# Turning the keys of five tiles on VectorE instead of TensorE

## The chip, the cores and the metric

The kernel runs on the 8 cores of one Trainium2 chip; every core runs the same program on its own share of the work, and no core waits for another inside it. The metric is the device time in microseconds of the slowest core. In the texts PE is TensorE's matmul, PEld its weight load, DVE is VectorE, ACT is ScalarE, POOL is GpSimd, SP is SyncE, which issues the DMAs.

## The reference, cut to what matters

One inference step of a mixing layer over 1024 prompt frames and 64 new frames of a running stream, all in fp32:

```
h = rmsnorm(x, norm_g);  proj = h @ w_in
q, k, v, g_a, f_pre, cb, cc, ch, g_c = split(proj)
k = rmsnorm(k per head of 64, k_g)          # q likewise
logf = log_sigmoid(f_pre + b_f);  c = cumsum(logf)
att  = softmax(q.k * 64**-0.5 + c_t - c_s, causal) @ v
u = cc * ch;  y = causal 3-tap convolution of u;  z = cb * y
out = x + concat[rmsnorm(att) * silu(g_a), rmsnorm(z) * silu(g_c)] @ w_out
```

It returns out, the normed k, v, logf and the last two rows of u. There are 8 heads of 64, so a frame's key has 512 values. What the change touches is the step from k as projected (frames on the partitions, 512 key values along the row) to the form that the scores need (key values on the partitions, frames along the row).

## The kernel before, in words

Each core owns 128 prompt frames and 10 of the new ones, but needs the keys and values of all frames. So it projects eight tiles of 128 frames (p = 0 to 7; tile 0 holds the new frames on most cores, tile 7 the core's own ones) with the columns k, v and f of the weights, and only its own frames with the other columns, which come as 24 weight blocks of 512 KB.

fp32 operands of the tile products are split in two parts, high and low, and each product is three matmuls. A tile's 1032 columns are cut in three chunks (0 and 1 hold the keys and a part of v, chunk 2 the rest of v and f); a chunk is 8 steps of 3 matmuls (`chunk_whole`, lines 1158 to 1160). Between the chunks PE multiplies one weight block of its own frames (`own`, line 1199, 16 recorded matmuls). Tiles 0 and 1 are projected together at the start; then one pass of the loop for each of the tiles 2 to 6 is, on PE: chunk 0, block b, the turning of a tile's keys (`turn_k`, lines 1180 to 1190), chunk 1, block b + 1, chunk 2, block b + 2. Pass 2 turns tiles 0 and 1, pass p turns tile p - 1 after that. Tile 7 follows in the order chunk 2, block 17, the turning of tile 6, a sum for the norm of z (line 1266), chunk 0, block 18, chunk 1, the sums of logf (lines 1275 and 1276), blocks 19 and 20, the turning of tile 7, blocks 21 to 23. Then come the scores, softmax, weighted sums and the output product.

All order is written out by hand: each engine runs its own list, and semaphores hold it where data or a buffer isn't ready. The chain for a tile's keys is:

- ACT squares chunks 0 and 1 (`square_a`, `square_b`), DVE sums the squares (`k_sum`, line 845), ACT takes the root (`k_root`), DVE scales the keys into `kn` (`k_norm`, lines 852 to 858; `kn` has two buffers, by p % 2).
- `turn_k` transposes the four 128x128 parts of `kn` on PE into PSUM bank 5 and raises `k_turned`.
- ACT copies the high part from the bank into `kt` (`kt_high`, line 613), DVE writes what is left (`kt_low`, line 874). `kt_low` frees bank 5 for the next tile.

The rest of a pass on DVE is `x_low` (line 823, the low part of the x tile after next), `take_block` for the three blocks (lines 885 to 906; it frees the bank of a block), `tok` (two small instructions) and, in pass 4, `q_norm` (lines 919 to 927). ACT has beside `kt_high` the matching `x_high`, the squares, `tok` and the evictions of v and f (`take_vf`, lines 602 and 603), which raise `vf_taken`.

After `vf_taken` of tile 7 DVE and ACT work out logf for all tiles: DVE lines 995 to 997 raise `f_step`, ACT takes Exp and Ln (lines 687 and 689, each with a table load), then `kt_high` of tile 6 and the root for z (line 692); DVE follows with `kt_low` of tile 6, the norm of z and lines 1007 to 1015, the last of which raises `lf_made`. PE waits for `lf_made` ahead of line 1275.

SP's list holds every load. `load_x` of the tile after next waits for `x_low`, since the raw tile has one buffer; a block is loaded when the seventh block before it has been used. The residual for the output (`y_out`, line 512) comes late in the list, after the keys of the core have been stored.

Of the kernel before, what the change touches and what calls it, by code (L numbers as in the profile page):

```python
# [17 lines left out]
F32 = mybir.dt.float32  # L18
# [4 lines left out]
P = 128  # L23
# [6 lines left out]
CJ = CD // P  # L30
# [38 lines left out]
HALVES = [(slice(0, HD), slice(HD, P)), (slice(HD, P), slice(0, HD))]  # L69
WARM = 21  # L70
QUAD = 32
MASKS = P + NS + P
K_NEW_IN = 6
RAW = 3
# [4 lines left out]
def build(nc, x_tiles, x_rows, x_own, w_kvf, w_blocks, small, squares, masks, cached_kt, cached_v,  # L79
          cached_lf, y_t, k_own, v_own, lf_own, k_new, v_new, lf_new, last_u):  # L80
    ctx = ExitStack()
    with ctx:
        LIMIT = 229368

        def region(first, end=LIMIT):
            spot = [first]

            def put(name, shape, dt):
                size = 2 if dt == BF16 else 4
                for n in shape[1:]:  # L90
                    size *= n
                t = nc.alloc_sbuf_tensor_at(name, shape, dt, offset=spot[0])
                spot[0] += (size + 31) // 32 * 32
                assert spot[0] <= end, (name, spot[0], end)
                return t
            return put, spot

        put, spot = region(16512)
# [73 lines left out]
        kn = put("kn", [P, 2, AD], F32)  # L172
# [12 lines left out]
        put, spot = region(first)  # L185
# [11 lines left out]
        put, spot = region(first)  # L197
# [20 lines left out]
        put, spot = region(x_at + KD * 2 * P * 4)  # L218
        ckt_at = spot[0]
        ckt = put("ckt", [P, CJ, PAST], F32)  # L220
        kd_a = region(ckt_at, spot[0])[0]("kd_a", [P, 4, SEQ], F32R)
        kd_b = region(first, first + PB * AD * 4)[0]("kd_b", [P, 2, SEQ], F32R)
        y_out = put("y_out", [P, NOUT, YC], F32)


        put, _ = region(sums_at, sums_end)
# [2 lines left out]
        ps = ctx.enter_context(nc.psum_tensor("ps", [P, 8, 512], F32))  # L229
# [39 lines left out]
        k_taken = sem("k_taken")  # L269
        vf_taken = sem("vf_taken")  # L270
        k_turned = sem("k_turned")
        kt_high_made = sem("kt_high_made")
        kt_low_made = sem("kt_low_made")
# [61 lines left out]
        LAST = NT - 1  # L335
# [32 lines left out]
        def block_used(b):  # L368
# [3 lines left out]
            branch, m = OUT_ITEMS[b - NOWN]  # L372
            return (out_z_made if branch == "z" else out_a_made), 2 * m + 2

        def own_cols(kind):

            return slice(0, OC) if kind in "Ch" else slice(HALO, HALO + YC)
# [30 lines left out]
        def _(sp):  # L408
# [23 lines left out]
            def load_block(b):  # L432
                i = slot(b)
                if b >= SLOTS:
                    sp.wait_ge(*block_used(b - SLOTS))
                elif i < RAW:
                    sp.wait_ge(w_low_made, KD)
                elif i == RAW:
                    sp.wait_ge(w_low_made, RAW + 1)
                elif i == RAW + 1:  # L440
                    sp.wait_ge(w_low_made, RAW + 1)
                    sp.wait_ge(x_low_made, 2)
                elif i > RAW + 1:
                    sp.wait_ge(own_normed, 1)
                sp.dma_start(block(b), w_blocks[b]).then_inc(block_loaded[i], 16)
# [63 lines left out]
            sp.wait_ge(vf_taken, NT)  # L509
            sp.dma_start(v_own, v_sb[:, OWN, :]).then_inc(v_stored, 16)  # L510
            load_block(NOWN + 3)
            sp.dma_start(y_out[:, :, :], x_own[:, :, HALO:HALO + YC]).then_inc(residual_loaded, 16)
            sp.wait_ge(u_kept, 2 * CJ)
            sp.dma_start(last_u, u_last[:, :, :]).then_inc(u_stored, 16)
# [26 lines left out]
        def _(act):  # L541
# [63 lines left out]
            def kt_high(p):  # L605
                t = TILES[p]
                act.wait_ge(k_turned, p + 1)
                bank = ps[:, 5, :].rearrange("p (j n) -> p j n", j=CJ)
                if p == 0:

                    act.activation(kt_new[:, :, :], bank[:, :, 0:NS], ACT.Copy, scale=gk[:, :])
                for odd, (r, _) in enumerate(HALVES):
                    ins = act.copy(kt[r, odd:NH:2, t * P:(t + 1) * P], bank[r])  # L613
                ins.then_inc(kt_high_made, 1)
# [34 lines left out]
            for p in range(2, LAST):  # L649
# [22 lines left out]
                if p == 5:  # L672

                    act.wait_ge(q_scaled, 1)
                    for odd, (r, other) in enumerate(HALVES):
                        for to in (r, other):
                            ins = act.copy(qp_hi[to, odd:NH:2, :], q_f[r, :, 0:P])
# [132 lines left out]
        def _(dve):  # L810
# [36 lines left out]
            def k_norm(p):  # L847

                t = TILES[p]
                heads = lambda a: a.rearrange("p (h d) -> p h d", d=HD)  # L850
                dve.wait_ge(k_rooted, p + 1)
                link(dve.reciprocal(k_inv[:, t, :], k_rms[:, t, :]))
                if p >= 2:
                    dve.wait_ge(k_turned, p - 1)
                na = K_A // HD
                for c, (h0, h1) in enumerate(((0, na), (na, NH))):
                    src = ps[:, chunk_bank(p, c), 0:(h1 - h0) * HD]
                    dve.tensor_tensor(heads(kn[:, p % 2, h0 * HD:h1 * HD]), heads(src),
                                      k_inv[:, t, h0:h1].unsqueeze(2).to_broadcast([P, h1 - h0, HD]), ALU.mult).then_inc(k_taken, 1)
                if t in (0, OWN):  # L860

                    dve.wait_ge(k_taken, 2 * p + 2)
                    out = k_out if t == OWN else k_fresh
                    r = P if t == OWN else NS
                    dve.tensor_tensor(heads(out[:, :]), heads(kn[0:r, p % 2, :]),
                                      gk_row[0:r, :].unsqueeze(1).to_broadcast([r, NH, HD]), ALU.mult).then_inc(k_gained, 1)

            def kt_low(p):
                t = TILES[p]
                dve.wait_ge(kt_high_made, p + 1)  # L870
                bank = ps[:, 5, :].rearrange("p (j n) -> p j n", j=CJ)
                cols = slice(t * P, (t + 1) * P)
                for odd, (r, other) in enumerate(HALVES):
                    ins = dve.tensor_tensor(kt[other, odd:NH:2, cols], bank[r], kt[r, odd:NH:2, cols].bitcast(F32), ALU.subtract)  # L874
                ins.then_inc(kt_low_made, 1)
# [88 lines left out]
            for p in range(2, LAST):  # L964
                b = OWN_AT[p][0]
                if p == 2:
                    kt_low(0)
                    take_block(b)
                    x_low(3)
                    k_sum(p)  # L970
                    take_block(b + 1)
                    kt_low(1)
                else:
                    x_low(p + 1)
                    if p == 6:
                        dve.wait_ge(q_high_made, 1)
                        dve.wait_ge(pads_made, 7)
                        for odd, (r, _) in enumerate(HALVES):
                            dve.tensor_tensor(qp_lo[r, odd:NH:2, :], q_f[r, :, 0:P], qp_hi[r, odd:NH:2, :].bitcast(F32), ALU.subtract)
                        for odd, (_, other) in enumerate(HALVES):  # L980
                            first_of = sel_s[0:HD, QUAD + odd * QS:P:QUAD].bitcast(F32)
                            ins = dve.tensor_copy(qp_lo[other, 2 + odd:NH:2, :], first_of.unsqueeze(2).to_broadcast([HD, CJ - 1, P]))
                        ins.then_inc(q_ready, 1)
                    take_block(b)
                    kt_low(p - 1)
                    k_sum(p)
                    take_block(b + 1)
                k_norm(p)
                tok(p + 1)
                if p == 4:  # L990
                    q_norm()
                take_block(b + 2)

            dve.wait_ge(vf_taken, NT)
            link(dve.tensor_tensor(fx[:, :, :], fx[:, :, :], b_bc[:, :].unsqueeze(1).to_broadcast([P, NT, NH]), ALU.add))
# [26 lines left out]
            n = NB * NH  # L1022
# [16 lines left out]
            for half in range(2):  # L1039
                first_of = sel_s[:, half * QS:half * QS + 1].bitcast(F32)  # L1040
                ins = dve.tensor_copy(sel[:, half, :], first_of.to_broadcast([P, P]))
# [114 lines left out]
        def _(pe):  # L1156
# [23 lines left out]
            def turn_k(p):  # L1180
                if p == 0:

                    pe.wait_ge(vf_taken, 2)
                    pe.wait_ge(consts_loaded, 32)
                else:
                    pe.wait_ge(kt_low_made, p)
                pe.wait_ge(k_taken, 2 * p + 2)
                for j in range(CJ):
                    m = pe.transpose(ps[:, 5, j * P:(j + 1) * P], kn[:, p % 2, j * P:(j + 1) * P], ident)  # L1189
                m.then_inc(k_turned, 1)  # L1190
# [49 lines left out]
            for p in range(2, LAST):  # L1240
                b = OWN_AT[p][0]
                pe.wait_ge(x_low_made, p + 1)
                chunk_whole(p, 0)
                own(b)
                if p == 4:

                    pe.wait_ge(q_squared, 1)
                    pe.wait_ge(pads_made, 7)
                    for n in range(2):
                        pe.matmul(ps[:, 6 + n, 0:2 * YC], head_ones[:, :], q_sq[:, 2 * n:2 * n + 2, :].rearrange("p j n -> p (j n)"),  # L1250
                                  start=True, stop=True).then_inc(q_summed, 1)
                turn_k(0 if p == 2 else p - 1)
                chunk_whole(p, 1)
                own(b + 1)
                if p == 2:
                    turn_k(1)
                chunk_whole(p, 2)
                own(b + 2)
# [1 line left out]
            pe.wait_ge(x_low_made, NT)  # L1260
            chunk_whole(LAST, 2)
            own(17)
            turn_k(LAST - 1)

            pe.wait_ge(z_folded, CJ - 1)
            pe.matmul(ps[:, 7, 0:YC], ones_f[:, :], z_sq[:, 0, :], start=True, stop=True).then_inc(z_summed, 1)
# [315 lines left out]
```

## Time and profile before

| | us |
|---|---|
| median of 3 runs | 211.66 (210.87 to 212.23) |
| the profiled execution, its own time | 210.67 |
| its span on the slowest core (core 3) | 208.7 |
| the spans of the 8 cores | 206.3 to 208.7 |
| PE busy | 200.5 |
| DVE busy | 115.0 |
| ACT busy | 89.3 |
| POOL busy | 19.0 |

All times inside the profile are counted from the start of the span of the profiled core. The time outside the span is 210.67 - 208.7 = 1.97 us. Matmul records overlap, since PE is pipelined: the chain of waits shows how far PE moves on with each piece, and its figures are the ones to add up; the mean duration of one matmul is not.

### The profile page before, as it was taken

Reading aid. Unit: us, or ns where it says so; the run is one execution under the profiler, and the core shown is the slowest. Engines: PE = TensorE matmul, PEld = TensorE weight load, DVE = VectorE, ACT = ScalarE, POOL = GpSimd, SP = SyncE. Lnnn points to the kernel's source line nnn. Section 1 sums busy time; section 2 is a strip of 40 time slices with the busy share of each in tenths; the row PEclk is TensorE's granted clock in tenths of the full one; section 3 lists DMA queues with packets and bytes.
Section 4 is the critical chain, followed back from the end, with each engine's and each line's share of the span. In section 5 each row is a group of like instructions: output and inputs, shape, how many; then the busy total and the mean of one; then the engine's idle time right before and its main releaser. Section 6 shows DMA issues by size and latency. Waiting matters only on the chain.

```text
span 208.7 us, 3863 instructions; the slowest of 8 cores (206.3 to 208.7 us)
## 1 busy us (share of the span) xinstructions
PE 200.5 (96%) x1539; PEld 191.1 (92%) x1539; DVE 115.0 (55%) x276; ACT 89.3 (43%) x168; POOL 19.0 (9%) x34
## 2 busy tenths in 40 slices
PE   8689999999999999999999999999999799999994
PEld 8589999999999999999999999999976668889993
DVE  0278549616527224695623840156856779885442
ACT  2375727465513334430437242671238363633400
POOL 3000600000000000000000002003007030001033
PEclk9969999999999999999999999999999999999999
DMA  5999896999994545055462230993998888120003
GB/s 83 273 338 309 274 310 138 315 274 332 306 357 166 203 113 190 1 203 143 159 200 104 101 105 0 245 357 108 292 305 266 182 261 193 24 80 0 3 0 110
DMA packets 13394, 38.72 MB, mean 186 GB/s; under 512 B 1888, under 2 KB 4064, under 8 KB 13248
## 3 DMA queue, kind: packets, MB, share of 16 engines
q1 hardware_dynamic: 13376, 38.47, 59.7%
q8 instruction: 12, 0.20, 0.4%
q14 instruction: 6, 0.05, 0.1%
HBM read 35.14 MB, written 1.37 MB: 175 GB/s over the span
## 4 chain that ended last, share of the span: by engine, by line
PE 89%; DVE 3%; DMA 3%; issue 1%; ACT 1%; SPq 0%; POOLq 0%; ACTq 0%
PE ps L1199 22%; PE ps L1158 15%; PE ps L1160 15%; PE ps L1159 15%; PE ps L1411 7%; PE ps L1396 4%; DMA xr<-in_x_tiles 3%; PE ps L1358 3%; PE ps L1189 2%; PE ps L1339 1%; DVE neg_max L1061 1%; PE ps L1287 1%; PE ps L1344 1%; PE ps L1302 1%; DVE prob L1068 1%
## 5 line engine op out<-in xcount | busy, mean ns | idle before, releaser
L1158 PE MATMUL ps<-w_hi,xh 128*128 128x320 f32 (+1 forms) x192 | 64.0, 333 | 2.6 <-DVE xh L828 2.0
L1160 PE MATMUL ps<-w_hi,xh 128*128 128x320 f32 (+1 forms) x192 | 62.0, 323 | 0.0
L1159 PE MATMUL ps<-w_lo,xh 128*128 128x320 f32 (+1 forms) x192 | 62.0, 323 | 0.0
L1158 PEld LDWEIGHTS ps<-w_hi,xh 128*128 128x128 f32 x192 | 36.7, 191 | 3.0 <-DVE w_lo L833 3.0
L1159 PEld LDWEIGHTS ps<-w_lo,xh 128*128 128x128 f32 x192 | 36.7, 191 | 0.0
L1160 PEld LDWEIGHTS ps<-w_hi,xh 128*128 128x128 f32 x192 | 36.6, 191 | 0.0
L1199 PE MATMUL ps<-ho,ring 128*128 128x138 f32 (+1 forms) x240 | 30.4, 281 | 0.0
L1199 PEld LDWEIGHTS ps<-ho,ring 128*128 128x128 f32 x240 | 29.7, 189 | 0.0
L1199 PE MATMUL ps<-ho,w_raw 128*128 128x138 f32 (+1 forms) x144 | 18.5, 281 | 0.0
L1199 PEld LDWEIGHTS ps<-ho,w_raw 128*128 128x128 f32 x144 | 18.0, 189 | 0.0
L833 DVE SCALAR_TENSOR_TENSOR w_lo<-w_raw,small_f,w_hi 128x1032 fp32r<-128x1032 f32 (+2 forms) x9 | 11.0, 1235 | 12.3 <-ACT w_hi L556 12.3
L874 DVE TENSOR_TENSOR kt<-ps,kt 64x512 fp32r<-64x512 f32 x16 | 11.0, 688 | 7.4 <-ACT kt L613 7.1
L716 ACT ACTIVATE prob<-ps,neg_max 128x1024 f32<-128x1024 f32 x8 | 8.9, 1118 | 14.2 <-DVE neg_max L1061 14.2
L613 ACT CAST kt<-ps 64x512 fp32r<-64x512 f32 x16 | 9.3, 579 | 10.2 <-PE ps L1189 10.1
L556 ACT ACTIVATE w_hi<-w_raw,small_f 128x1032 fp32r<-128x1032 f32 (+2 forms) x9 | 9.6, 1064 | 9.2 <-DMA w_raw<-in_w_kvf 9.0
L602 ACT ACTIVATE v_sb<-ps,x_inv 128x384 f32<-128x384 f32 x8 | 4.6, 577 | 19.9 <-PE ps L1160 19.9
L823 DVE TENSOR_TENSOR xh<-xr,xh 128x1024 fp32r<-128x1024 f32 (+1 forms) x8 | 9.3, 1158 | 4.2 <-ACT xh L548 4.1
L791 POOL TENSOR_TENSOR z_sq<-z_sq 128x138 f32<-128x138 f32 x3 | 1.3, 446 | 102.8 <-ACT z_sq L682 102.5
L1061 DVE TENSOR_REDUCE neg_max<-ps 128x1 f32<-128x1024 f32 x8 | 9.8, 1219 | 0.4 <-PE ps L1346 0.4
L563 ACT ACTIVATE xt<-xt 128x1024 f32<-128x1024 f32 x8 | 8.4, 1047 | 2.7 <-DMA xt<-in_x_rows 2.7
L548 ACT CAST xh<-xr 128x1024 fp32r<-128x1024 f32 (+1 forms) x8 | 8.0, 994 | 2.9 <-DMA xr<-in_x_tiles 2.9
L1358 PE MATMUL ps<-squares_f,prob 128*128 128x128 f32 x64 | 8.5, 275 | 0.4 <-DVE prob L1068 0.4
(188 smaller groups left out, 268.3 us busy)
## 6 DMA issues: line engine op xcount, KB each, us to landing
ring<-in_w_blocks SPq DMA_DIRECT2D x20, 512.0 KB, 5.5
w_raw<-in_w_blocks SPq DMA_DIRECT2D x12, 512.0 KB, 5.5
w_raw<-in_w_kvf SPq DMA_DIRECT2D x8, 516.0 KB, 10.1
xt<-in_x_rows SPq DMA_DIRECT2D x8, 512.0 KB, 4.6
xr<-in_x_tiles SPq DMA_DIRECT2D x6, 512.0 KB, 5.8
ckt<-in_cached_kt SPq DMA_DIRECT2D x2, 1024.0 KB, 10.0
cv<-in_cached_v SPq DMA_DIRECT2D x1, 2048.0 KB, 11.7
kd_a<-kt SPq DMA_DIRECT2D x4, 256.0 KB, 3.4
```

The costliest lines, as they stand in the source:

```text
L556: act.activation(w_hi[:, k, c0:c1], w_raws[k % RAWS][:, c0:c1], ACT.Copy, scale=gx[:, k:k + 1]).then_inc(w_high_made if c1 == KVF else w_f ...
L613: ins = act.copy(kt[r, odd:NH:2, t * P:(t + 1) * P], bank[r])
L823: dve.tensor_tensor(v[:, ks, 1, :], x_raw(p)[:, ks, :], v[:, ks, 0, :].bitcast(F32), ALU.subtract).then_inc(x_low_made, 1)
L833: dve.scalar_tensor_tensor(out=w_lo[:, k, c0:c1], in0=w_raws[k % RAWS][:, c0:c1], scalar=gx[:, k:k + 1], in1=w_hi[:, k, c0:c1].bitcast(F32 ...
L874: ins = dve.tensor_tensor(kt[other, odd:NH:2, cols], bank[r], kt[r, odd:NH:2, cols].bitcast(F32), ALU.subtract)
L1061: dve.tensor_reduce(neg_max[:, i:i + 1], ps[:, s:s + 2, :].rearrange("p b n -> p (b n)"), AX, ALU.max, negate=True).then_inc(max_made, 1)
L1158: pe.matmul(out, a_hi, b_hi_, start=first, stop=False)
L1159: pe.matmul(out, a_hi, b_lo_, start=False, stop=False)
L1160: return pe.matmul(out, a_lo, b_hi_, start=False, stop=last)
L1199: m = pe.matmul(out, w[:, k, :], ho[:, k, cols], start=k == 0, stop=k == KD - 1)
L1358: m = pe.transpose(ps[:, 5 + g, n * P:(n + 1) * P], prob[:, i % 2, b * P:(b + 1) * P], ident)
L1411: m = pe.matmul(ps[:, bank, 0:YC], w[:, n % 2, k, :], src[:, k, :], start=k == 0, stop=k == CJ - 1)
```

## The change: what it does, and the diff

For the tiles 2 to 6 the turning leaves PE. DVE does it at the end of pass p, after the last `take_block` of the pass: 16 transposes, each of 32 partitions by 4 x 32 values (the same 32x32 place in each of the four 128x128 parts), from `kn` into a new buffer `k_side` in SBUF. `kt_high` and `kt_low` read `k_side` for these tiles and bank 5 for tiles 0, 1 and 7. `k_side` lies where `y_out` lies later, so the load of the residual gets a wait for `kt_low` of tile 6.

```diff
+Q32 = 32
...
+        y_at = spot[0]
         y_out = put("y_out", [P, NOUT, YC], F32)
+        k_side = region(y_at, spot[0])[0]("k_side", [P, CJ, P], F32)
...
+        def turned_keys(p):
+            return ps[:, 5, :].rearrange("p (j n) -> p j n", j=CJ) if p < 2 or p == LAST else k_side[:, :, :]
...
             load_block(NOWN + 3)
+            sp.wait_ge(kt_low_made, LAST)
             sp.dma_start(y_out[:, :, :], x_own[:, :, HALO:HALO + YC]).then_inc(residual_loaded, 16)
...
             def kt_high(p):
-                bank = ps[:, 5, :].rearrange("p (j n) -> p j n", j=CJ)
+                bank = turned_keys(p)
...
             def k_norm(p):
-                if p >= 2:
+                if p in (2, 3):
                     dve.wait_ge(k_turned, p - 1)
...
+            def k_turn(p):
+                dve.wait_ge(k_taken, 2 * p + 2)
+                if p:
+                    dve.wait_ge(kt_low_made, p)
+                keys = kn[:, p % 2, :].rearrange("p (j n) -> p j n", j=CJ)
+                for i in range(0, P, Q32):
+                    for d in range(0, P, Q32):
+                        ins = dve.transpose(k_side[d:d + Q32, :, i:i + Q32], keys[i:i + Q32, :, d:d + Q32])
+                ins.then_inc(k_turned, 1)
...
             def kt_low(p):
-                bank = ps[:, 5, :].rearrange("p (j n) -> p j n", j=CJ)
+                bank = turned_keys(p)
...
                 take_block(b + 2)
+                k_turn(p)
...
-                turn_k(0 if p == 2 else p - 1)
+                if p == 2:
+                    turn_k(0)
                 chunk_whole(p, 1)
...
             own(17)
-            turn_k(LAST - 1)
```

## Rows read from the trace of the kernel before

**Rows 1.** The page, part 1: busy time, share of the span, instructions.

```profile
PE 200.5 (96%) x1539; PEld 191.1 (92%) x1539; DVE 115.0 (55%) x276; ACT 89.3 (43%) x168; POOL 19.0 (9%) x34
```

**Rows 2.** The page, part 4: the chain that ended last, by engine and line.

```profile
PE ps L1199 22%; PE ps L1158 15%; PE ps L1160 15%; PE ps L1159 15%; PE ps L1411 7%; PE ps L1396 4%; DMA xr<-in_x_tiles 3%; PE ps L1358 3%; PE ps L1189 2%; PE ps L1339 1%; DVE neg_max L1061 1%; PE ps L1287 1%; PE ps L1344 1%; PE ps L1302 1%; DVE prob L1068 1%
```

**Rows 3.** Waits of PE alone: us in total, times, longest; first and third.

```profile
PE ps L1158 <- DVE xh L828: 2.0, 1, 2.0
...
PE ps L1376 <- DVE pt_s L1100: 0.7, 1, 0.7
```

**Rows 4.** Chain in order of time, pass 3: start us, us, what.

```profile
62.54 0.44 PE ps L1189 x4
62.98 0.15 PE ps L1158
```

**Rows 5.** DVE's groups by shape: count, busy us, mean ns of one, idle before.

```profile
L874 DVE TENSOR_TENSOR kt<-ps,kt 64x512 fp32r<-64x512 f32 x16 | 11.0, 688 | 7.4 <-ACT kt L613 7.1
...
L919 DVE RECIPROCAL scratch<-scratch 128x552 f32<-128x552 f32 x1 | 3.6, 3584 | 0.0
...
L1089 DVE TENSOR_TENSOR y_out<-ps,y_out 128x138 f32<-128x138 f32 x8 | 2.3, 294 | 0.9 <-PE ps L1411 0.9
...
L1041 DVE CAST sel<-sel_s 128x128 fp32r<-128x128 f32 x2 | 0.4, 223 | 0.0
...
L1150 DVE TENSOR_TENSOR y_out<-y_out,y_sum 128x138 f32<-128x138 f32 x1 | 0.3, 303 | 0.0
```

**Rows 6.** DVE's timeline, pass 5: start us, us, [idle before, releaser].

```profile
95.07 0.30 DVE L887 COPY c_sb<-ps 128x142 f32<-128x142 f32 x1
...
98.60 0.44 DVE L891 TENSOR_TENSOR u_sb<-ps,c_sb 128x130 f32<-128x130 f32 x3 [1.97 <-PE ps L1199]
...
102.92 0.69 DVE L845 TENSOR_REDUCE k_ss<-k_sq 128x8 f32<-128x512 f32 x1 [1.00 <-ACT k_sq L584]
104.44 0.29 DVE L904 TENSOR_TENSOR z<-ps,y_cv 128x128 f32<-128x128 f32 x1 [0.83 <-PE ps L1199]
...
105.08 0.76 DVE L858 TENSOR_TENSOR kn<-ps,k_inv 128x320 f32<-128x320 f32 x2
```

**Rows 7.** Chain in order of time, last block of pass 5.

```profile
108.68 1.94 PE ps L1199 x16
```

**Rows 8.** DVE's timeline from the end of pass 6 to `lf_made`.

```profile
128.14 0.30 DVE L885 COPY gc<-ps 128x138 f32<-128x138 f32 x1 [4.65 <-PE ps L1199]
133.21 0.23 DVE L995 TENSOR_TENSOR fx<-fx,small_f 128x64 f32<-128x64 f32 x1 [4.76 <-ACT fx L603]
...
133.70 0.23 DVE L997 TENSOR_TENSOR f<-fx,f 128x64 f32<-128x64 f32 x1
...
143.09 0.15 DVE L1015 SCALAR_TENSOR_TENSOR lf<-fx,f 64x8 f32<-64x8 f32 x1
```

**Rows 9.** ACT's timeline in the same stretch.

```profile
133.19 1.28 ACT L687 ACT_TABLE_LOAD   x1
134.49 0.26 ACT L687 ACTIVATE f<-f 128x64 f32<-128x64 f32 x1
```

**Rows 10.** PEld's timeline at the sums of logf.

```profile
143.59 0.33 PEld L1275 LDWEIGHTS ps<-lf,squares_f 128*128 128x128 f32 x2
```

**Rows 11.** ACT's groups by shape: count, busy us, mean ns of one.

```profile
L613 ACT CAST kt<-ps 64x512 fp32r<-64x512 f32 x16 | 9.3, 579 | 10.2 <-PE ps L1189 10.1
...
L677 ACT CAST qp_hi<-scratch 64x512 fp32r<-64x512 f32 x4 | 2.5, 616 | 0.0
```

**Rows 12.** SP's queue in order of time: start us, us, transfer.

```profile
96.66 0.33 SPq L414 DMA_DIRECT2D xr<-in_x_tiles  x1
98.59 0.33 SPq L445 DMA_DIRECT2D w_raw<-in_w_blocks  x1
...
148.74 1.19 SPq L512 DMA_DIRECT2D y_out<-in_x_own  x1
```

**Rows 13.** The page, part 6: count, KB each, median us to landing.

```profile
xr<-in_x_tiles SPq DMA_DIRECT2D x6, 512.0 KB, 5.8
```

## The prediction, made before the change was run

> **What bounds the kernel now.** I read the page's busy times first: PE is at work for 96% of the span, DVE for 55%, ACT for 43% [rows 1]. Since an average says nothing of a single stretch, the chain of waits came next: its shares lie on PE's own lines, the tile products and the blocks first, and the turning of keys, line 1189, holds 2% of it [rows 2]. Then PE's waits: the largest lies in the first 12 us and the next ones in the attention, of which the largest is 0.7 us [rows 3]. Between them, through the passes 2 to 6 and tile 7, PE waits for nothing. In that stretch each piece of work taken from PE brings the end nearer by its own length, as long as what PE waits for comes no later than PE does. So two things have to be read: what the piece is worth on PE, and how much time the engines that get it have to spare.
>
> **Taken from PE.** One turning moves the chain on from 62.54 to 62.98, four transposes in 0.44 us [rows 4]. The other turnings in the chain are of the same length; no gap stands before or after. Five of eight go: 5 x 0.44 = 2.2 us. Nothing else on PE changes.
>
> **Added on DVE.** 16 instructions per tile, 80 in all, each 128 values on each of 32 partitions, SBUF to SBUF. No row shows a transpose on DVE, so its price is bounded. Below stands the 128x128 copy between SBUF tiles, 0.223 us; above, the costliest row per value, the reciprocal, 3584 / 552 = 6.5 ns a value, 0.83 us for 128 [both rows 5]. I take the price of an instruction that handles one value after the other: 0.303 us for 138 values and 0.688 for 512 [rows 5] give 1.03 ns a value above a fixed 0.16 us, so 0.29 us for 128. It is nearest because a transpose computes nothing and moves each value once. Do neighbours overlap? Line 874 changes the partitions it reads and writes from one instruction to the next, and its 16 take 11.0 us, 0.688 each [rows 5]: no overlap, and the transposes change theirs every time too. With a gap of about 0.01 us an instruction comes to 0.30 us, a tile to 4.8 us; by the bounds 3.6 to 13.3 us.
>
> The Trainium skill (VectorE: DVE Perf Modes, The three transpose paths) gives 311 ns for a 128x128 bf16 pass in 32x32 blocks on VectorE, and its Rules for kernel authors send a full 128x128 transpose to TensorE where PSUM will do as its target. By 311 ns a tile would be an estimated 5.0 us, and the sum below would come out the same; that rule of the Trainium skill speaks for the second rival.
>
> **Is it hidden in the passes?** The tightest is pass 5, since q_norm at the end of pass 4 makes DVE late: take_block ends at 95.37, and the turning of tile 4 goes in there [rows 6]. Behind it stand x_low, the next take_block, kt_low, k_sum and k_norm, which PE's chunk 0 of tile 6 needs. Between 95.37 and the end of k_norm at 105.84 DVE idles 1.97 + 1.00 + 0.83 = 3.8 us [rows 6]. PE reaches that chunk at 108.68 + 1.94 = 110.62 [rows 7], 0.44 earlier against DVE after the change, so 4.3 us more are free: 8.1 us of cover for 4.8, or 0.51 us per instruction. The other passes have more idle time on DVE and start on time.
>
> Queued behind the later x_low on SP: the load of the next x tile leaves at 96.66 now and at about 101 after, and the block load behind it, at 98.59, with it [rows 12]. An x tile lands 5.8 us after its issue [rows 13], so by 107; the tile it is for starts on PE a whole pass after 110.62, and the block is used in that pass. Cost: nothing. The new wait ahead of the residual's load: that load leaves at 148.74 [rows 12], and kt_low of tile 6 is over before lf_made at 143.24 [rows 8]. Cost: nothing.
>
> **Is it hidden behind tile 7?** The turning of tile 6 follows a take_block that ends at 128.44, and DVE then idles until 133.21 for ACT's fx [rows 8]: 4.77 us of cover. Line 997 ends at 133.93, but ACT, busy with a table load from 133.19, starts Exp at 134.49 [rows 8, 9]: 0.56 more. Cover 5.33 us, 0.333 per instruction, for 4.8 us. It fits, by half a microsecond, and this is the place that decides.
>
> **A small wait that appears.** The chain from vf_taken of tile 7 over Exp, Ln, kt_high, the root and DVE to lf_made doesn't get shorter, but PE's way beside it loses the 0.44 of tile 6's turning. lf_made comes at 143.24, PE's weight load for the sums at 143.59 [rows 8, 10]: 0.35 of slack. kt_high stands in that chain and reads SBUF in place of PSUM: 0.616 against 0.579 us [rows 11], two of them, 0.07 more. For kt_low the two reads differ by 0.303 - 0.294 = 0.01 us [rows 5]. So PE waits about 0.44 + 0.09 - 0.35 = 0.18, with the way of the signal 0.2 us. Bounds: 0 and 0.5.
>
> **The sum**: -2.2 + 0.2 = -2.0 us. The profiled span goes from 208.7 to 206.7, its time from 210.67 to 208.7. That execution is 1.0 us below the median of the runs shown; against the median 211.66 I forecast 209.7 us, 0.94% less. From the sums of logf to the end, each load and each wait hangs on steps that move up with PE.
>
> **Rivals.**
> 1. *The turning outlasts its cover at tile 7.* For: the price comes from no transpose and the cover is only 11% above it. Against: only a second step per value brings it there. At two steps, 0.16 + 2 x 0.132 = 0.42 us, or 0.43 with the gap, a tile takes 6.9 us; f1 and so lf_made come 6.9 - 5.33 = 1.6 us late, and PE waits for them. Time: 209.7 + 1.6 = 211.3.
> 2. *DVE sets the pace, slower than before.* Same place, but from 16c - 5.33 > 2.0, so c above 0.46 us, the wait at the sums of logf eats more than was gained; above 0.51 chunk 0 of tile 6 waits as well. At c = 0.60, each 32x32 block paid nearly by itself, it is 9.6 - 5.33 = 4.3 at the sums and 9.6 - 8.1 = 1.5 at tile 6: 209.7 + 5.8 = 215.5. Over 1% slower begins at about 0.55. For: 80 short instructions, each on other partitions than the one before. Against: line 874 shows no charge for changing them.
> 3. *The gain doesn't reach the end, or the diff doesn't take it.* In the attention DVE, ACT and DMAs stand in the chain too, and a late cache or block load could hold PE at the old time: 211.7. Against: PE's waits there name DVE and ACT steps that start from PE's own [rows 3]. The diff does remove five calls of turn_k and leaves three, so that part I hold for sure.
>
> **How the numbers follow.** Forecast 0.60, rival 1 0.21, rival 2 0.10, rival 3 0.09. About 1%, 2.1 us, is what a measurement of this kernel tells from no change; the forecast lies just inside. The three runs shown spread by 0.3% to either side of their median, so of the forecast's 0.60 some 0.26 end beyond 1%, and 0.08 more for a turning that costs less and a lf_made that isn't late (209.5): faster 0.35. Rivals 1 and 3 and the rest of the forecast are within 1%: 0.55. Slower is rival 2: 0.10. Range: the forecast's repeats and the two bounds reach down to 208.5; upward it takes in rival 1 and rival 3, 211.7. Rival 2 stays out, and with it the upper end of the transpose's price. The forecast's own range is 208.7 to 210.4.
>
> **What would show it.** Right: line 1189 left with 12 transposes, the chain of the passes without it from pass 3 on, so that the weight load for the sums of logf, at 143.59 before [rows 10], starts near 141.6; 80 transposes of about 0.29 us on DVE, none overlapping; fx no later than 5.3 us after the take_block before the turning; a wait of about 0.2 us of PEld at line 1275 for DVE's lf. Rival 1 shows as a wait of 1 us or more at that line, with Exp starting well after its table load ends; rival 2 as waits of PE's lines 1158 to 1160 for DVE's kn too; rival 3 as the sums of logf about 2 us earlier and a new wait in the attention. The forecast is wrong if a transpose takes over 0.33 us, or if PE's passes don't close up.

## The result and the profile after

The changed kernel takes 208.43 us (median of 4 runs, 207.84 to 209.43) beside 211.34 us for the kernel before; the ratio is 0.987 with an interval of 0.983 to 0.990. Timed once more on another chip it took 209.18 beside 211.11, ratio 0.991 (0.987 to 0.995). The forecast was 209.7 us, 0.94% less. Both intervals hold a gain of 1.0%.

The page of the changed kernel, part 1 (busy time) and the group of the new line from part 5:

```profile
PE 197.1 (96%) x1519; PEld 187.0 (91%) x1519; DVE 138.7 (67%) x356; ACT 89.8 (44%) x168; POOL 18.9 (9%) x34
...
L884 DVE STREAM_TRANSPOSE k_side<-kn 32x128 f32<-32x128 f32 x80 | 24.2, 303 | 1.2
```

DVE does 23.7 us more than in [rows 1] and the end still comes earlier. A transpose takes 0.303 us; the five tiles take 24.2 us of busy time, 25.2 with the gaps between the instructions. On PE, line 1209 is the old line 1189:

```profile
L1209 PE MATMUL ps<-squares_f,kn x12: 272/273/273, 43.0 to 144.8; 128*128 128x128 f32 x12
```

Twelve of 32 transposes are left there.

To see where the time went, the program is cut at points on PE that every kernel here has: the first matmul of the first weight block, the first for the sums of q (in pass 4), the first for the sums of logf, and the last for the output. All cores of one execution agree on these stages within 0.1 us as long as the granted clock is whole, so a tenth can be read; the table has the median core to a hundredth, since two of its differences are small. In us, each from the first start on one line to the first (for the output, the last) on the next:

| kernel | first block to sums of q | sums of q to sums of logf | sums of logf to last output |
|---|---|---|---|
| before | 44.70 | 63.83 | 61.64 |
| changed | 44.26 | 62.10 | 61.70 |
| difference | -0.44 | -1.73 | +0.06 |

One turning goes in the first stage (tile 2) and four in the second (tiles 3 to 6), 0.44 us each, which makes -0.44 and -1.76. What the small wait at the sums of logf takes back shows as 0.06 in the last stage, since the first matmul there starts in step and is then stretched. The whole is -2.1 us, and the attention behind that wait gives nothing back.

That is less than the 2.9 us between the two profiled spans (208.7 and 205.8). What is left lies outside the stages: in the profiled execution of before the first block starts at 32.7 to 35.2 us on the eight cores, and the slowest core is one of the two at 35.2; in that of the changed kernel it starts at 33.2 to 34.2, at 33.8 on the slowest core. The end, from the last output matmul to the end of the span, is 3.3 us in the one and 3.9 in the other. So -1.4 - 2.1 + 0.6 = -2.9. Whether the earlier start belongs to the change is what runs 1, 5 and 6 below ask.

The place that was to decide is the turning of tile 6. DVE's timeline there, then ACT's, then PEld's (start us, us, instruction, [idle before, releaser]); they answer to [rows 8 to 10]:

```profile
125.05 0.30 DVE L904 COPY gc<-ps 128x138 f32<-128x138 f32 x1 [2.35 <-PE ps L1219]
125.27 5.04 DVE L884 STREAM_TRANSPOSE k_side<-kn 32x128 f32<-32x128 f32 x16
130.34 0.23 DVE L1015 TENSOR_TENSOR fx<-fx,small_f 128x64 f32<-128x64 f32 x1
...
130.83 0.23 DVE L1017 TENSOR_TENSOR f<-fx,f 128x64 f32<-128x64 f32 x1
...
139.95 0.15 DVE L1035 SCALAR_TENSOR_TENSOR lf<-fx,f 64x8 f32<-64x8 f32 x1
...
130.10 1.28 ACT L695 ACT_TABLE_LOAD   x1
131.40 0.26 ACT L695 ACTIVATE f<-f 128x64 f32<-128x64 f32 x1
...
139.91 0.19 PEld L1180 LDWEIGHTS ps<-w_hi,xh 128*128 128x128 f32 x1
140.16 0.30 PEld L1295 LDWEIGHTS ps<-lf,squares_f 128*128 128x128 f32 x2
```

The 16 transposes start on the heels of the copy and end at 130.31; the next instruction, fx, starts 0.26 us after ACT has evicted v and f (130.08), line 1017, whose result Exp reads (the prediction's f1), ends at 131.06, and ACT's table load holds Exp until 131.40 anyway. So the turning is hidden with 0.34 us to spare. At the bottom of the fence the loads of weights follow each other by 0.15 us until line 1295, which stands 0.25 us behind its predecessor: the wait for lf_made (140.10) is 0.1 us.

Two rows of the same chain on DVE, first before and then with the change, for the account of that wait further down:

```profile
140.15 0.73 DVE L1003 TENSOR_TENSOR z<-z,z_inv 128x552 f32<-128x552 f32 x1
140.91 0.30 DVE L885 COPY gc<-ps 128x138 f32<-128x138 f32 x1
...
137.13 0.73 DVE L1023 TENSOR_TENSOR z<-z,z_inv 128x552 f32<-128x552 f32 x1
137.78 0.29 DVE L904 COPY gc<-ps 128x138 f32<-128x138 f32 x1
```

And pass 5, which answers to [rows 6]:

```profile
93.16 5.05 DVE L884 STREAM_TRANSPOSE k_side<-kn 32x128 f32<-32x128 f32 x16
98.24 1.23 DVE L831 TENSOR_TENSOR xh<-xr,xh 128x1024 fp32r<-128x1024 f32 x1
...
104.09 0.76 DVE L866 TENSOR_TENSOR kn<-ps,k_inv 128x320 f32<-128x320 f32 x2
...
108.00 0.31 DVE L906 COPY c_sb<-ps 128x142 f32<-128x142 f32 x1 [2.62 <-PE ps L1219]
```

DVE works without a pause from 93.16 on, delivers the keys at 104.85, and PE ends its block at 108.0 and goes on to chunk 0 of tile 6: 3.1 us to spare.

### The profile page after: what moved, and what is told of

It reads as the page before. It is cut to its first block, busy times and chain, and to the rows that moved or that the text cites. A ratio compares the mean times of both kernels' runs of the same rounds, so it can differ in the third digit from the quotient of the medians.

```text
span 205.8 us, 3895 instructions; the slowest of 8 cores (204.6 to 205.8 us)
## 1 busy us (share of the span) xinstructions
PE 197.1 (96%) x1519; PEld 187.0 (91%) x1519; DVE 138.7 (67%) x356; ACT 89.8 (44%) x168; POOL 18.9 (9%) x34
## 4 chain that ended last, share of the span: by engine, by line
PE 88%; DMA 5%; DVE 2%; SPq 1%; issue 1%; ACT 1%; POOLq 0%; ACTq 0%
PE ps L1219 22%; PE ps L1178 14%; PE ps L1179 14%; PE ps L1180 14%; PE ps L1431 7%; DMA w_raw<-in_w_kvf 5%; PE ps L1416 4%; PE ps L1378 4%; PE ps L1359 2%; PE ps L1364 1%; PE ps L1307 1%; PE ps L1322 1%; PE ps L1209 1%; DVE w_lo L841 1%; SPq L424 1%
## 5 line engine op out<-in xcount | busy, mean ns | idle before, releaser
L1178 PEld LDWEIGHTS ps<-w_hi,xh 128*128 128x128 f32 x192 | 36.1, 188 | 3.6 <-DVE w_lo L841 3.6
L1179 PEld LDWEIGHTS ps<-w_lo,xh 128*128 128x128 f32 x192 | 36.1, 188 | 0.0
L1180 PEld LDWEIGHTS ps<-w_hi,xh 128*128 128x128 f32 x192 | 36.1, 188 | 0.0
L884 DVE STREAM_TRANSPOSE k_side<-kn 32x128 f32<-32x128 f32 x80 | 24.2, 303 | 1.2
L893 DVE TENSOR_TENSOR kt<-k_side,kt 64x512 fp32r<-64x512 f32 x10 | 6.9, 687 | 3.1 <-ACT kt L621 2.9
L621 ACT CAST kt<-k_side 64x512 fp32r<-64x512 f32 x10 | 6.2, 616 | 6.4 <-DVE k_side L884 6.3
```

Source lines behind the costliest of these rows:

```text
L884: ins = dve.transpose(k_side[d:d + Q32, :, i:i + Q32], keys[i:i + Q32, :, d:d + Q32])
L1178: pe.matmul(out, a_hi, b_hi_, start=first, stop=False)
L1179: pe.matmul(out, a_hi, b_lo_, start=False, stop=False)
L1180: return pe.matmul(out, a_lo, b_hi_, start=False, stop=last)
```

## The experiments

Theory A: PE is the bound, so the change is worth the PE time that it takes away, 5 x 0.44 us less the small wait, as long as the turning on DVE is hidden. The rivals are named in the expectations. The runs 1 to 4 were made on a chip that grants less than the full clock in parts of each execution (0.91 to 0.99 on average by core), in the kernel before as well; there I read the middle stage, on the cores 0 to 3, whose clock in that stage was whole for runs 1 to 3.

**Run 1, the changed kernel again.**

> The changed kernel, timed in more rounds. Theory A (only PE's own length counts): five turnings of 0.44 us go, 0.1 us comes back as a wait at the sums of logf, so from the first weight block on PE to the last output matmul 168.1 us pass (170.2 before), on every core, and the ratio is 0.990 (0.986 to 0.993). Theory B (the change shortens the start too, before the first weight block): the ratio stays at 0.986 or below, and on the median core the first weight block starts 0.7 us or more earlier than the 33.9 us of before.

Measured: 214.78 us beside 217.75, ratio 0.986, with a spread from 212.5 to 217.0 and from 216.4 to 232.1, which makes the ratio say little. The middle stage is 62.1 us on the cores 0 to 3, as in theory A. The first block starts at 33.9 to 35.7, no earlier than anywhere else. Inconclusive on the time, so it was repeated (run 6).

**Run 2, no turning, the same order.**

```diff
-                for i in range(0, P, Q32):
-                    for d in range(0, P, Q32):
-                        ins = dve.transpose(k_side[d:d + Q32, :, i:i + Q32], keys[i:i + Q32, :, d:d + Q32])
+                ins = dve.tensor_copy(k_side[:, :, :], keys[:, :, :])
```

> The 16 transposes of a tile are replaced by one copy of the scaled keys into the side buffer (128x512), so the keys of tiles 2 to 6 stay unturned: the turning itself is left out, the order and the waits stay. Theory A: 24 us less of work on DVE move nothing but the small wait at line 1295: 0.0 to 0.1 us faster than the changed kernel, stage from first block to last output matmul 168.0 to 168.1. Rival C (DVE's 25 us cost the end something, by buffers that come free later or loads that leave later): over 0.5 us faster than the changed kernel.

DVE's group of the copy (count, busy us, mean ns):

```profile
L882 DVE COPY k_side<-kn 128x512 f32<-128x512 f32 x5 | 2.3, 464 | 0.1
```

With 0.46 us in place of 5.05 per tile the middle stage is 62.1 us on the cores 0 to 3, the same as with the turning. The 23 us of transposes cost the end nothing there. The weight load for the sums of logf stands 0.24 us behind its predecessor, as with the change (0.25), so the small wait isn't the work of the transposes either. Rival C falls for that stage; the times of this run (216.41) carry the clock.

**Run 3, tile 6 back on PE.**

```diff
-            return ... if p < 2 or p == LAST else k_side[:, :, :]
+            return ... if p < 2 or p >= LAST - 1 else k_side[:, :, :]
...
-                k_turn(p)
+                if p < LAST - 1:
+                    k_turn(p)
...
             own(17)
+            turn_k(LAST - 1)
```

> Only tiles 2 to 5 are turned on DVE; tile 6 goes back to PE, behind block 17 as before the change. Theory A: PE gets 0.44 us back and loses the 0.1 us wait at the sums of logf: 0.3 us longer than the changed kernel from first block to last output matmul (168.4). Rival D (the turning of tile 6 on DVE sits at the limit of its cover and costs what it saves): the same 168.1 or less.

First and last start of the matmuls at both ends of the middle stage, core 0:

```profile
L1271 PE MATMUL ps<-scratch,head_ones x4: 395/396/396, 81.7 to 82.4; 128*128 128x276 f32 x4
...
L1297 PE MATMUL ps<-lf,squares_f x2: 277/278/278, 144.2 to 144.3; 128*128 128x136 f32 x2
```

144.2 - 81.7 = 62.5 us, and 62.5 or 62.6 on the cores 1 to 3: 0.4 longer than with the change, 0.34 expected. The two matmuls of line 1297 last 277 ns; in the changed kernel the first of them is stretched to 338 by the wait, and here the wait is gone. Theory A holds to a tenth, rival D falls: tile 6 is worth its turning though it is the tightest.

**Run 4, each tile turned twice.**

```diff
+        k_twice = put_side("k_twice", [P, CJ, P], F32)
...
-                for i in range(0, P, Q32):
+                for to in (k_twice, k_side):
+                    for i in range(0, P, Q32):
...
```

> Each tile is turned twice on DVE, first into a second buffer that nobody reads: 10.1 us per tile in place of 5.05. By the covers read ahead of the change (8.1 us at chunk 0 of tile 6, 5.33 at tile 7) and the changed kernel's trace: PE waits about 2 us for chunk 0 of tile 6, some 3 us more for v and f of tile 6 ahead of tile 7's chunk 2, and the f chain of tile 7 comes late by the rest, 10 us in all at the sums of logf: about 218 us, stage 178. If DVE had cover to spare everywhere (rival E), under 212.

PE's waits on core 0 (us in total, times, longest):

```profile
PE ps L1298 <- DVE lf L1038: 4.0, 1, 4.0
PE ps L1222 <- DVE u_sb L913: 3.5, 1, 3.5
PE ps L1181 <- DVE kn L868: 2.6, 1, 2.6
...
PE ps L1181 <- ACT fx L613: 2.0, 1, 2.0
```

Measured: 231.56 us, 16.8 more than run 1 beside it; the middle stage 76.6 us on core 0, 14.5 more. Three of the waits are the expected ones: chunk 0 of tile 6 for DVE's keys (2.6, expected 2), v and f of tile 6 (2.0, expected 3), the sums of logf (4.0, expected 5). The fourth, PE's block 13 for the product of block 11 on DVE, 3.5 us at the end of pass 5, I had not counted; it comes first, and the wait of 2.6 us for the keys of that pass follows right behind it. Together the four are 12.1 us. Behind the two in pass 5 the granted clock falls, on core 0 (stretch, us, busy time of each engine, granted clock, DMA share, GB/s):

```profile
116.00:120.00 4.00, 1.76 (x7) 1.79 (x8) 3.40 (x13) 2.99 (x8) 0.00 (x0) 0.81 0.24 92
120.00:124.00 4.00, 4.00 (x24) 4.00 (x24) 3.82 (x14) 3.11 (x5) 0.00 (x0) 0.76 0.91 317
```

That accounts for at most 4 x 0.19 + 4 x 0.24 = 1.7 of the other 2.4 us; where the rest lies was not traced. So the direction was right, one of four places was missing, and the price was too low. The wait for DVE's keys is no measure of the cover in pass 5, since PE had already waited 3.5 us ahead of it.

**Run 5, the kernel before again.**

> The kernel before, run again as if it were a change: what a comparison makes of no change, and where the first weight block on PE starts in another execution of it. Theory A (the part of the profiled executions' difference that lies ahead of the first weight block belongs to the execution, not to the change): the first weight block starts at 33 to 36 us here, apart by 1 us or more between cores or against the 32.7 to 35.2 seen; from there to the last output matmul 170.2 us again. Theory B (the change shortens the start): 33.9 or later on the median core, and the changed kernel's again earlier by 0.7 us or more.

The ratio is 1.001 (0.9985 to 1.0034). The stages are 44.7, 63.8 and 61.6 us, equal to those of the first execution. The first block, on the cores 6 and 7 of this one execution:

```profile
L1199 PE MATMUL ps<-ho,ring x240: 278/280/287, 36.3 to 155.0; 128*128 128x138 f32 x88, 128*128 128x142 f32 x32
...
L1199 PE MATMUL ps<-ho,ring x240: 278/280/287, 33.3 to 152.0; 128*128 128x138 f32 x88, 128*128 128x142 f32 x32
```

The start differs by 3.0 us between two cores of one execution, more than by anything that is compared here. The same two cores from 12 to 15 us (columns as above), core 6 first:

```profile
12.00:15.00 3.00, 2.59 (x9) 2.59 (x10) 2.64 (x4) 2.58 (x3) 0.00 (x0) 0.52 0.99 328
...
12.00:15.00 3.00, 3.00 (x22) 3.00 (x21) 2.74 (x3) 2.18 (x3) 0.00 (x0) 1.00 1.01 334
```

On core 6 PE has just waited 3.2 us for DVE's part of the first x tile (xh), and then runs at 0.52 of the full clock, close to the lower of its two levels; on core 7 the wait is 1.1 us and the clock stays whole. So 2.1 of the 3.0 us are the longer wait, and a lower clock follows behind it. Since the metric takes the slowest core, it takes the latest start with it.

**Run 6, the changed kernel again, same chip as run 5.**

> The changed kernel, timed again beside the kernel before. Theory A: ratio 0.990 (0.987 to 0.993), stage from the sums of q to the sums of logf 62.1 us (63.8 before). Theory B: ratio 0.986 or less.

Measured: 209.18 us, ratio 0.991 (0.987 to 0.995), middle stage 62.1 us. The first block starts at 33.3 to 35.1. The mean of its six runs is 2.1 us below that of the runs of before beside it (209.16 and 211.29, without one of 236.18 in which two cores had a granted clock of 0.84), which is the -2.1 of the stages; the median over all cores and runs falls from 207.6 to 205.3 us. These are theory A's numbers; theory B's 0.986 lies just outside the interval's lower end, and its earlier start is not there.

What exceeds 1% in the first comparison is the lot of the starts, as far as these runs show. On this chip the mean granted clock of a core was 0.992 or less in 56 of 208 cases with the kernel before (26 executions of 8 cores, the one of 236.18 left out) and in 12 of 48 with the changed one, about a quarter in both, so nothing here shows that the change makes the lower clock rarer. In the profiled execution of before core 3, the slowest, had it, at 0.50 from 12 to 15 us (core 0, as late, did not); in that of the changed kernel no core had it ahead of the first block.

**Run 7, tile 0 on DVE too.**

```diff
-            return ... if p < 2 or p == LAST else k_side[:, :, :]
+            return ... if p == 1 or p == LAST else k_side[:, :, :]
...
-                if p in (2, 3):
+                if p == 3:
...
             take_block(1)
+            k_turn(0)
...
+                    pe.wait_ge(vf_taken, 2)
+                    pe.wait_ge(consts_loaded, 32)
...
-                if p == 2:
-                    turn_k(0)
```

> Tile 0 is turned on DVE too, between the take of block 1 and tok of tile 2. Theory A: PE loses another 0.44 us in pass 2 and waits nowhere new, since DVE idles there for 3.35 us and then 2.5 us: first weight block to the sums of q 43.9 us (44.3 with the change, 44.7 before), 0.2% faster than the changed kernel. Rival F: DVE, now late in pass 2, delivers k_norm of tile 2 or x_low of tile 4 late, and PE waits in pass 3 or 4 for as much as it gained or more.

The turning of tile 1, which stays on PE, takes over the two waits that stood ahead of tile 0's. On core 0:

```profile
L1222 PE MATMUL ps<-ho,ring x240: 278/280/287, 33.5 to 149.7; 128*128 128x138 f32 x88, 128*128 128x142 f32 x32
...
L1273 PE MATMUL ps<-scratch,head_ones x4: 395/396/396, 77.4 to 78.1; 128*128 128x276 f32 x4
```

The first stage is 43.83 us on all cores (the starts shown, rounded to a tenth, give 43.9), 0.43 less than with the change, the others 62.1 and 61.7. The time is 208.74 us, ratio 0.989 (0.985 to 0.992) beside 0.991 for the changed kernel on the same chip. The intervals overlap, so the 0.2% between the two is shown by the stage, not by the times. Its stages add up to the least of all versions, and rival F falls.

**Run 8, six more transposes ahead of tile 6's turning.**

```diff
+                if p == LAST - 1:
+                    for i, d in ((0, 0), (0, 32), (0, 64), (0, 96), (32, 0), (32, 32)):
+                        dve.transpose(k_twice[d:d + Q32, :, i:i + Q32], keys[i:i + Q32, :, d:d + Q32])
```

> Ahead of tile 6's turning DVE makes six more transposes into a buffer that nobody reads: 22 x 0.316 = 6.9 us in place of 5.05. In the changed kernel ACT's Exp starts 0.34 us after DVE's f1 is ready, so 1.9 us more should bring Exp and lf_made 1.55 us later, and PE waits 1.65 us at the sums of logf: stage from the sums of q to the sums of logf 63.7 us (62.1). This is rival 1 of the prediction made on purpose; a cover wider than read would leave 62.1.

Measured: the middle stage is 65.4 us, 3.3 more than with the change and not 1.6; the time 214.75 us, 5.6 more than run 6. Two things came on top. DVE's timeline, POOL's and PEld's on core 5:

```profile
139.63 0.55 DVE L1033 RECIPROCAL f<-f 128x64 f32<-128x64 f32 x1
140.22 2.02 DVE L1034 TENSOR_SCALAR f<-f 128x64 f32<-128x64 f32 x1
142.27 0.23 DVE L1035 TENSOR_TENSOR f<-f,f 128x64 f32<-128x64 f32 x1
...
140.27 1.92 POOL L806 MEMSET neg_ct<- 128x2176 f32 x1 [14.26 <-PE ps L1185]
...
143.40 0.30 PEld L1300 LDWEIGHTS ps<-lf,squares_f 128*128 128x128 f32 x2 [3.46 <-DVE lf L1040]
```

A TENSOR_SCALAR of 64 values, 0.20 us in the kernels before and after, takes 2.02 and ends when POOL's clearing of neg_ct ends. In the changed kernel the same instruction runs at 138.80, ahead of that memset at 140.43. The second thing is the granted clock after the wait. Stretches on core 0 (us, busy time of each engine, then the granted clock, DMA share, GB/s):

```profile
143.00:146.00 3.00, 0.66 (x3) 0.66 (x4) 2.75 (x7) 0.08 (x1) 1.13 (x1) 0.78 0.60 205
146.00:150.00 4.00, 4.00 (x19) 4.00 (x19) 1.65 (x4) 0.22 (x1) 0.00 (x0) 0.50 0.99 381
150.00:154.00 4.00, 4.00 (x30) 4.00 (x29) 2.78 (x14) 0.69 (x2) 0.00 (x0) 0.81 0.66 230
```

PE is back at work from 145.3, but at 0.50, the lower of its two levels, 1.2 GHz: 19 matmuls in 4 us. From the sums of logf to the first transposes of the decay 10.4 us pass with the change, and here 11.9 to 13.4 on seven cores; on core 5, whose clock stayed whole though its wait was as long, 10.4.

**Run 9, the same with POOL's memset behind lf_made.**

```diff
             pool.wait_ge(chunk_made, 3 * NT)
+            pool.wait_ge(lf_made, 1)
```

> As the run with six more transposes ahead of tile 6's turning, and POOL's clearing of neg_ct (1.92 us) now also waits for lf_made. Theory G (the second half of that run's wait of 3.2 us is the 64-value TENSOR_SCALAR of the f chain, 2.02 us in place of 0.20, caught behind POOL's memset which ran from 140.27 to 142.19 on that core): the TENSOR_SCALAR takes 0.2 us again, PE waits 1.4 to 1.7 us at the sums of logf, and the stage from the sums of q to the sums of logf is 63.7 us (65.4 there, 62.1 with the change). Rival H (the cover at tile 7 is simply smaller than read, by 1.6 us): 65.4 again.

```profile
142.00 0.20 DVE L1035 TENSOR_SCALAR f<-f 128x64 f32<-128x64 f32 x1
...
143.42 1.92 POOL L807 MEMSET neg_ct<- 128x2176 f32 x1 [15.63 <-DVE lf L1041]
...
143.36 0.30 PEld L1301 LDWEIGHTS ps<-lf,squares_f 128*128 128x128 f32 x2 [1.64 <-DVE lf L1041]
```

These are again DVE's, POOL's and PEld's timelines, on core 0. The TENSOR_SCALAR is back at 0.20 us, the wait at 1.64, the middle stage at 63.6, 1.5 above the changed kernel's. Theory G holds by its numbers, and rival H falls: the cover at tile 7 is what was read. In the profiled execution no core lost clock after this shorter wait: the last stage is 61.7 or 61.8 us on all. That execution took 210.50 us and another one 210.87. The other six took 217.8 to 218.5 us, with a granted clock of 0.93 to 0.94 on two to six of their cores, where the nine of the kernel before beside them took 210.1 to 212.7. No trace of the six was kept, so whether the wait has to do with it stays open.

**Run 10, tile 7 on DVE too.**

```diff
             k_norm(LAST)
+            k_turn(LAST)
...
-            turn_k(LAST)
...
-            sp.wait_ge(kt_low_made, LAST)
+            sp.wait_ge(kt_low_made, NT)
```

> Tile 7 is turned on DVE as well, behind its k_norm (the residual's load then waits for kt_low of tile 7). PE loses 0.44 us, but the take of block 19 comes 5.05 us later on DVE, and PE's block 21 waits for it. Theory A (only a turning that DVE can hide pays): blocks 21 to 23 end 4.3 us later than with the change, so 10.4 us from the sums of logf to the first transposes of the decay become 14.7, and the time rises by 4 us and more, above the kernel before. If the tail had cover like the passes, it would fall by 0.4.

DVE's timeline on core 6, then PE's longest wait:

```profile
145.70 5.04 DVE L884 STREAM_TRANSPOSE k_side<-kn 32x128 f32<-32x128 f32 x16
150.78 0.30 DVE L904 COPY gc<-ps 128x138 f32<-128x138 f32 x1
...
PE ps L1220 <- DVE gc L904: 4.2, 1, 4.2
```

From the sums of logf to the transposes of the decay 15.8 us or more pass on every core (10.4 with the change, 14.7 expected); the profiled execution took 215.27 us, the other one 239.12 with a granted clock of 0.83 on two cores. The wait is the expected one; behind it the clock is again the lower one, 0.50 from 152 to 155 us on core 6, which accounts for most of the rest. Where DVE's next instruction is what PE waits for, the same 5 us of turning cost more than the 0.44 they save.

## Why the prediction was right, and which of its steps missed

- **What PE loses.** 2.2 us were forecast. The stages show 0.44 for one turning and 1.73 for four. Right, and shown by undoing one (run 3) and adding one (run 7). The weight load for the sums of logf, expected near 141.6, stands at 140.16 in an execution that starts its first block 1.4 us earlier.
- **The price of a transpose.** 0.29 us and a 0.01 gap were taken from the nearest rows; measured 0.303 and 5.05 us a tile in place of 4.8, so 5% too low. That no two overlap was right. That the price came so near is in part luck: it was read off instructions of other kinds, and no row of the kernel before showed a transpose. The 311 ns of the Trainium skill (VectorE: DVE Perf Modes, The three transpose paths) lie 3% above what this trace has for fp32 in 32x128 pieces. The rule of the Trainium skill (VectorE: DVE Perf Modes, Rules for kernel authors) to take TensorE for a 128x128 transpose would have kept the 2.1 us on the engine that is the bound: the trace weighs 0.44 us there against 5.05 on one that idles.
- **The cover in pass 5.** 8.1 us read, so 3.3 to spare at 4.8; the trace has 3.1 at 5.05, which makes a cover of 8.2. Right.
- **The cover at tile 7.** 5.33 us read; 5.04 + 0.34 = 5.38 measured, and 22 transposes gave the wait that follows from it once POOL was out of the way (run 9).
- **The small wait at the sums of logf.** Forecast 0.2, measured 0.1 at the weight load, 0.06 of it in the stages: the term was at least twice too large. ACT's copies from SBUF do take 0.616 us in place of 0.579, and lf_made comes 0.06 us ahead of the weight load that waited for it. But the chain from the end of ACT's fx to lf_made, which was to grow by 0.09, went from 10.07 to 10.02 us: the copies' 0.07 are in it, and the take of block 18 follows line 1003 (1023 in the changed kernel) 0.11 sooner, from start to start 0.65 in place of 0.76. Why it does is not shown.
- **The queues.** The load of the x tile left at 99.50 us in pass 5 (101 forecast, in an execution that starts 1.4 later) and the residual's load at 145.06, with no wait behind either. Right.
- **The size of the whole.** -2.0 forecast, -2.1 in the stages, -2.1 us between the means of the second comparison. The -2.9 of the first comparison has 0.8 in it that no stage shows. The border of 1% went right through the result: 1.3% by the first comparison, 0.9% by the second. The prediction held within 1% to be the likelier side (0.55 against 0.35); the stages and the second comparison fall there, the first one does not, by its starts. Its median, 208.43 us, is also 0.07 below the stated range as written in us; as a ratio to the runs of before beside it, 0.987, it is inside (208.5 / 211.66 = 0.985).
- **The prices of rivals 1 and 2** were too low, and these steps missed. Rival 1's sum, "f1 and so lf_made come 6.9 - 5.33 = 1.6 us late", left out that a later f chain runs into POOL's memset, which doubles the wait (run 8 against run 9), and that PE's clock falls behind the longer wait. Rival 2's sum counted two places, and the doubled turning showed four.

## What to carry to other kernels

Where one engine is the bound through a whole stretch, price a piece of work by its time on that engine alone: 5 us on an idle DVE bought 0.44 us on PE, and that trade paid five times (six with tile 0) and failed where PE stood waiting for the next DVE instruction. Before moving work, read the cover as a duration at each place, from the last free moment of the receiving engine to the moment at which somebody waits, and look at what else shares that window once the chain is late. When a gain is near 1% and the metric is the slowest of eight cores, compare stages between fixed points of the program: they repeat to 0.1 us where the start alone moves the time by 1 to 3.

## What the runs showed of the hardware

- A DVE TENSOR_SCALAR of 128x64 between SBUF tiles, 0.20 us by itself, took 2.02 us beside a POOL MEMSET of 1.92 us, and 0.20 again when the memset was moved. The Trainium skill (SBUF — State Buffer, SBUF: two separate sides) says that VectorE in a two-port mode and GpSimd take a shared pair of ports as an exclusive lock for a whole instruction, which whoever starts first gets while the other blocks. The trace agrees on the blocking, 2.02 against 0.20. It doesn't show who was first: the held instruction is recorded 0.05 us ahead of the memset on all eight cores (140.22 and 140.27 on core 5), and whether it ran in a two-port mode no run shows.
- A wait of PE of 3.2 us (3.5 by the weight loads) in the middle of dense work was followed by several microseconds at a granted clock of 0.50 on the core shown, and by 1.5 to 3.1 us lost on seven of eight cores (run 8). In the profiled execution of run 9, after a wait of 1.6 us by the weight loads, none lost any; its untraced executions leave open whether that holds always. So a wait can cost more than its length, which no sum here had.
- The same program starts its first weight block between 33.3 and 36.3 us on the cores of one execution. On the latest, PE waits 3.2 us for DVE's part of the first x tile and has a granted clock of 0.52 from 12 to 15 us; on the earliest it is 1.1 us and 1.00 (run 5). Why that wait is longer on one core than on another was not tried.
